# Attention scores in plain fp32, a third gather buffer, and cached values summed on TensorE, in a one-layer hybrid step on eight cores

**Trace summary.** The page is one execution under the profiler, slowest core; times in us unless marked ns, Lnnn a source line. Parts: engine busy times, 40 slices in busy tenths (PEclk is TensorE's granted clock), DMA queues, the critical chain, the costliest instruction groups (busy, mean ns, idle before and its releaser), DMA issues.

```text
span 272.4 us, 4098 instructions; the slowest of 8 cores (265.5 to 272.4 us)
## 1 busy us (share of the span) xinstructions
PE 244.5 (90%) x1589; PEld 228.8 (84%) x1589; DVE 203.3 (75%) x323; ACT 125.2 (46%) x172; POOL 64.8 (24%) x38
## 2 busy tenths in 40 slices
PE   8598699999999999999994999996999499999970
PEld 8497589899998889989992989883999499999970
DVE  0689799965989279979669949999369995686325
ACT  3693855337345356354103197603771129073430
POOL 0066033321605014603534012042005101000002
PEclk9799799999999999999997999997999779999995
DMA  6978717225040228360666201402432615099002
GB/s 169 297 258 284 268 33 237 85 77 168 5 152 0 77 30 290 87 224 0 166 176 201 86 0 36 121 22 77 96 136 85 180 45 154 2 259 378 5 2 78
DMA packets 12291, 34.37 MB, mean 126 GB/s; under 512 B 2288, under 2 KB 4208, under 8 KB 12272
## 3 DMA queue, kind: packets, MB, share of 16 engines
q1 hardware_dynamic: 9968, 25.72, 29.8%
q0 software_dynamic: 2304, 8.39, 11.1%
HBM read 33.02 MB, written 1.08 MB: 125 GB/s over the span
## 4 chain that ended last, share of the span: by engine, by line
PE 53%; DVE 22%; DMA 11%; issue 6%; ACT 4%; SPq 2%; DVEq 0%; ACTq 0%
PE ps L1130 8%; DMA xraw<-in_xT 7%; PE ps L1131 7%; PE ps L1132 7%; PE ps L1156 5%; PE ps L1276 5%; PE ps L1208 5%; PE ps L1255 4%; PE ps L1183 4%; DMA cbuf<-in_cache_a_k,index 3%; DVE yc L854 3%; PE ps L1229 3%; PE ps L1246 3%; DVE yc L843 2%; DVE full L795 2%
## 5 line engine op out<-in xcount | busy, mean ns | idle before, releaser
L1130 PE MATMUL ps<-xh,wh 128*128 128x342 f32 x216 | 72.5, 336 | 3.5 <-DVE full L795 3.5
L1131 PE MATMUL ps<-xl,wh 128*128 128x342 f32 x216 | 70.1, 325 | 0.0
L1132 PE MATMUL ps<-xh,wl 128*128 128x342 f32 x216 | 70.0, 324 | 0.0
L1130 PEld LDWEIGHTS ps<-xh,wh 128*128 128x128 f32 x216 | 41.7, 193 | 5.9 <-issue 5.8
L1131 PEld LDWEIGHTS ps<-xl,wh 128*128 128x128 f32 x216 | 41.7, 193 | 0.4 <-issue 0.2
L1132 PEld LDWEIGHTS ps<-xh,wl 128*128 128x128 f32 x216 | 41.7, 193 | 0.0
L506 POOL TENSOR_TENSOR wl<-wraw,wh 128x1024 fp32r<-128x1024 f32 x9 | 25.4, 2825 | 57.6 <-ACT wh L560 57.5
L1208 PEld LDWEIGHTS ps<-xo,wraw 128*128 128x128 f32 x192 | 23.4, 195 | 1.4 <-issue 1.4
L1208 PE MATMUL ps<-xo,wraw 128*128 128x130 f32 x192 | 24.1, 279 | 0.0
L623 ACT ACTIVATE E<-E,negmax 128x1024 f32<-128x1024 f32 x12 | 13.8, 1149 | 15.6 <-DVE negmax L818 15.6
L795 DVE TENSOR_TENSOR full<-ps,rstd 128x342 f32<-128x342 f32 x36 | 17.9, 506 | 3.9 <-PE ps L1132 3.3
(11 more groups left out here) (207 smaller groups left out, 469.2 us busy)
## 6 DMA issues: line engine op xcount, KB each, us to landing
wraw<-in_w_in SPq DMA_DIRECT2D x23, 512.0 KB, 5.1
xraw<-in_xT SPq DMA_DIRECT2D x8, 513.0 KB, 12.1
wo_raw<-in_w_out SPq DMA_DIRECT2D x8, 512.0 KB, 8.9
x_own<-in_x_own SPq DMA_DIRECT2D x1, 520.0 KB, 20.8
out_y<-yg SPq DMA_DIRECT2D x2, 260.0 KB, 2.2
restart<-in_c_restart SPq DMA_DIRECT2D x1, 513.0 KB, 4.5
wraw_first<-in_w_in SPq DMA_DIRECT2D x1, 512.0 KB, 22.2
mask<-in_c_mask_a SPq DMA_DIRECT2D x1, 512.0 KB
```

The lines of the kernel that those rows point to most:

```text
L1130: pe.matmul(out, wh[i][:, k, :], xh[:, k, cols], start=start, stop=False)
L1131: pe.matmul(out, wh[i][:, k, :], xl[:, k, cols], start=False, stop=False)
L1132: return pe.matmul(out, wl[i][:, k, :], xh[:, k, cols], start=False, stop=stop)
```

**Starting point.**

| what | value |
|---|---|
| median of 3 runs | 273.58 us (272.46 to 276.89) |
| the profiled execution, its own time | 274.58 us |
| span of its slowest core (the one profiled) | 272.4 us |
| spans of all cores | 265.5 to 272.4 us |
| TensorE matmul busy | 244.5 us (90%) |
| VectorE busy | 203.3 us (75%) |
| ScalarE busy | 125.2 us (46%) |
| GpSimd busy | 64.8 us (24%) |
| granted TensorE clock, mean of this core | 0.951 |

**Computes.**

```python
def diff_attn_prompt(q, k, v, lam):          # one block of 128 queries is one core's
    sc = jnp.einsum("bqhcd,bkhcd->bhcqk", qblk, k) * DK_A ** -0.5   # 4 heads x 2, 32 deep
    p = jax.nn.softmax(where(causal, sc, -inf), axis=-1)
    pd = p[:, :, 0] - lam * p[:, :, 1]
    return jnp.einsum("bhqk,bkhd->bqhd", pd, v)

def diff_attn_sample(q, k_new, v_new, k_past, v_past, lam):   # k_past, v_past: 4096 cached rows
    s_past = jnp.einsum("bqhcd,bkhcd->bhcqk", q, k_past) * DK_A ** -0.5
    p = jax.nn.softmax(jnp.concatenate([s_past, s_new], axis=-1), axis=-1)
    pd = p[:, :, 0] - lam * p[:, :, 1]
    return (jnp.einsum("bhqk,bkhd->bqhd", pd[..., :p_len], v_past)     # the sum that is moved
            + jnp.einsum("bhqk,bkhd->bqhd", pd[..., p_len:], v_new))
# dilated_sample (branch C) does the same over 3 x 128 cached rows, with 4 heads of 64.
```

**Patch.** Score matmuls read the projected keys and queries as they are, in plain fp32, with one matmul where three stood; the rounding and subtracting steps on ScalarE, GpSimd and VectorE are gone, and key tiles get two buffers of their own. The gathers use three buffers. The cached values are summed on TensorE: a chunk is four matmuls, each with 32 columns of weights (4 used, 28 zero) against 256 value columns, into four partition groups of one PSUM slot; VectorE adds that slot to an accumulator and picks the head's row at the end by a mask. The same is done once for branch C. The order of the steps is left as it is; the "kout" steps take the places of "ksplit", and gathers are issued one chunk earlier.

```diff
-RING_W, RING_F, RING_C = 3, 3, 2
+RING_W, RING_F, RING_C = 3, 3, 3
...
-    ("qa0", 0): [("ksplit", "ka0"), ("qsplit", 0)],
-    ("xb0", 0): [("par", 0)],
+    ("qa0", 0): [("kout", "ka0")],
+    ("xb0", 0): [("par", 0), ("gather", 2)],
...
-    ("gb2", 0): [("gate", "gb2"), ("gather", 9)],
+    ("gb2", 0): [("gate", "gb2"), ("gather", 10)],
...
-    ("xb3", 1): [("gather", 10), ("pv", 2), ("pv", 3), ("gatef", 2), ("svch", 1), ("svC", 0), ("lru1", 2)],
+    ("xb3", 1): [("gather", 11), ("pv", 2), ("pv", 3), ("gatef", 2), ("svch", 1), ("svC", 0), ("lru1", 2)],
...
-    if kind in ("own", "vturn", "turn", "pv", "coreT", "rep", "smax1", "smax2", "sden", "svsum", "sms", "ystat"):
+    if kind in ("svch", "svC", "own", "vturn", "turn", "pv", "coreT", "rep", "smax1", "smax2", "sden", "svsum", "sms", "ystat"):
...
-        KH, KL = at("KH", [P, S], F32R), at("KL", [P, S], F32R)
+        kfull = [at(f"kfull{i}", [P, TW]) for i in range(2)]
...
+        wpad = at("wpad", [P, PPP, 32])
...
+        epad = at("epad", [P, 4, 32])
+        byrow = at("byrow", [P, 32])
...
GpSimd:
                 elif i >= NCH + RING_C:
-                    pool.wait_ge(v_used, i - NCH - RING_C + 1)
+                    job_complete(pool, ("svch", i - NCH - RING_C))
...
                 if kind == "kch" and arg >= 1:
-                    gather(arg + 1)
-                if kind == "ksplit":
-                    pool.wait_ge(kh_done, K_SPLIT_NO[arg] + 1)
-                    pool.tensor_tensor(KL[:], full_of(arg)[:, 0:S], KH[:].bitcast(F32), ALU.subtract).then_inc(kl_done, 1)
+                    gather(arg + 2)
...
ScalarE:
-                    act.activation(KH[:], full_of(arg)[:, 0:S], ACT.Copy).then_inc(kh_done, 1)
-                if kind == "qsplit":
-                    evacuated(act, ("own", Q_TILES[arg]))
-                    act.activation(QH[:, arg, :], qf[:, arg, :], ACT.Copy).then_inc(qh_done, 1)
...
VectorE:
             def sum_exps():
+                dve.memset(wpad[:], 0.0)
+                dve.memset(epad[:], 0.0)
+                dve.tensor_reduce(byrow[:], ident[:].rearrange("p (g n) -> p n g", n=32), AX, ALU.add)
                 dve.wait_ge(sexp_done, 1)
...
-                dve.tensor_tensor(wa[:], sc[:, :, 0:HCA:2], sc[:, :, 1:HCA:2], ALU.add)
+                dve.tensor_tensor(wpad[:, :, 0:HA], sc[:, :, 0:HCA:2], sc[:, :, 1:HCA:2], ALU.add).then_inc(wpad_done, 1)
...
             def value_chunk(c):
...
-                link(dve.tensor_tensor(by_head, by_head,
-                                       wa[:, CH * c:CH * (c + 1), :].unsqueeze(3).to_broadcast([P, CH, HA, W_BR // HA]), ALU.mult))
+                j = ("svch", c)
+                job_complete(dve, j)
                 if c == 0:
-                    ins = dve.tensor_tensor(vacc[:], v[:, 0:2, :], v[:, 2:4, :], ALU.add)
+                    ins = dve.tensor_copy(vacc[:, 0, :], bank(j, W_BR))
                 else:
-                    link(dve.tensor_tensor(vacc[:], vacc[:], v[:, 0:2, :], ALU.add))
-                    ins = dve.tensor_tensor(vacc[:], vacc[:], v[:, 2:4, :], ALU.add)
-                ins.then_inc(v_used, 1)
+                    ins = dve.tensor_tensor(vacc[:, 0, :], bank(j, W_BR), vacc[:, 0, :], ALU.add)
+                ins.then_inc(slot_read[SLOT[j]], 1)
...
TensorE:
-                        for q, key, start, stop in ((QH, KH, True, False), (QH, KL, False, False), (QL, KH, False, True)):
-                            for j, r in zip(js, rows):
-                                ins = pe.matmul(banks(j)[:, k0:k0 + 512], q[r:r + d, t, 0:P], key[r:r + d, k0:k0 + 512],
-                                                start=start, stop=stop)
+                        for j, r in zip(js, rows):
+                            ins = pe.matmul(banks(j)[:, k0:k0 + 512], qf[r:r + d, t, 0:P], full_of(n)[r:r + d, k0:k0 + 512],
+                                            start=True, stop=True)
...
+                if kind == "svch":
+
+                    i = NCH + arg
+                    if arg == 0:
+                        pe.wait_ge(wpad_done, 1)
+                    pe.wait_ge(c_in[i % RING_C], 16 * (i // RING_C + 1))
+                    slot_free(pe, js[0])
+                    for g in range(CH):
+                        ins = pe.matmul(ps[32 * g:32 * g + 32, BANK[js[0]], 0:W_BR], wpad[:, CH * arg + g, :], cbuf[i % RING_C][:, g, :],
+                                        start=True, stop=True)
+                    ins.then_inc(job_done, 1)
```

More of the change, by code:

```diff
@@ L67 @@
 V_ORDER = [n for n in BIG if n[0] == "v"]
-RING_W, RING_F, RING_C = 3, 3, 2
+FULL_ORDER = [n for n in BIG if n[0] in "vx"]
+RING_W, RING_F, RING_C = 3, 3, 3
 SUM_POOL, SUM_DVE = (0, 1, 3, 4), (2, 5, 6, 7)
@@ L76 @@
 AFTER = {
-    ("qa0", 0): [("ksplit", "ka0"), ("qsplit", 0)],
-    ("xb0", 0): [("par", 0)],
+    ("qa0", 0): [("kout", "ka0")],
+    ("xb0", 0): [("par", 0), ("gather", 2)],
     ("xb0", 1): [("sA", 0)],
-    ("qa1", 0): [("qsplit", 1), ("prob", 0), ("sA", 1), ("dg", 0), ("gather", 0), ("gather", 1)],
-    ("va0", 0): [("turn", 0), ("ksplit", "ka1"), ("rep", 0)],
+    ("qa1", 0): [("prob", 0), ("sA", 1), ("dg", 0), ("gather", 0), ("gather", 1)],
+    ("va0", 0): [("turn", 0), ("kout", "ka1"), ("rep", 0)],
     ("va0", 1): [("prob", 1), ("conv", 0)],
@@ L87 @@
     ("kc0", 2): [("sA", 3), ("kch", 2)],
-    ("qc0", 0): [("ksplit", "kc0"), ("qsplit", 2)],
+    ("qc0", 0): [("kout", "kc0")],
     ("xb1", 0): [("prob", 3), ("kch", 3)],
@@ L91 @@
     ("xb1", 2): [("turn", 3)],
-    ("qc1", 0): [("qsplit", 3)],
     ("kc1", 0): [("sC", 0), ("lru3", 0)],
@@ L95 @@
     ("kc1", 2): [("kch", 6)],
-    ("gb1", 0): [("ksplit", "kc1"), ("gate", "gb1")],
+    ("gb1", 0): [("kout", "kc1"), ("gate", "gb1")],
     ("xb2", 0): [("kch", 7), ("dg", 1)],
@@ L105 @@
     ("xb3", 0): [("sden", 0), ("vturn", "va1"), ("svch", 0)],
-    ("xb3", 1): [("gather", 10), ("pv", 2), ("pv", 3), ("gatef", 2), ("svch", 1), ("svC", 0), ("lru1", 2)],
-    ("xb3", 2): [("gather", 11), ("turn", 4), ("turn", 5), ("lru2", 2), ("rms", 0), ("svch", 2)],
+    ("xb3", 1): [("gather", 11), ("pv", 2), ("pv", 3), ("gatef", 2), ("svch", 1), ("svC", 0), ("lru1", 2)],
+    ("xb3", 2): [("gather", 12), ("turn", 4), ("turn", 5), ("lru2", 2), ("rms", 0), ("svch", 2)],
     ("ga0", 0): [("gate", "ga0")],
-    ("vc0", 0): [("gather", 12), ("lru3", 2), ("svch", 3)],
-    ("vc0", 1): [("gather", 13), ("conv", 3)],
+    ("vc0", 0): [("gather", 13), ("lru3", 2), ("svch", 3)],
+    ("vc0", 1): [("gather", 14), ("conv", 3)],
     ("ga1", 0): [("gate", "ga1"), ("coreT", 0), ("svch", 4)],
-    ("vc1", 0): [("gather", 14), ("vturn", "vc0"), ("gatef", 3), ("svch", 5), ("lru1", 3)],
-    ("vc1", 1): [("gather", 15), ("pv", 4), ("pv", 5), ("svch", 6), ("lru2", 3)],
+    ("vc1", 0): [("gather", 15), ("vturn", "vc0"), ("gatef", 3), ("svch", 5), ("lru1", 3)],
+    ("vc1", 1): [("pv", 4), ("pv", 5), ("svch", 6), ("lru2", 3)],
     ("vc1", 2): [("turn", 6), ("turn", 7), ("lru3", 3), ("svch", 7), ("woload", 0)],
@@ L195, in order_of @@
     return {a: i for i, (k, a) in enumerate([s for s in STEPS if s[0] == kind])}
-K_SPLIT_NO, Q_SPLIT_NO, GATE_NO = order_of("ksplit"), order_of("qsplit"), order_of("gate")
+GATE_NO = order_of("gate")
 PAR, ST_CONV, ST_H, GSUB, G_PRE, G_POST, QUARTER, LAMS = 0, 32, 44, 48, 49, 57, 65, 66
@@ L274, in build @@
         c_base = top[0]
-        cbuf = [at(f"cbuf{i}", [P, CH, W_BR]) for i in range(RING_C)]
+        cbuf = [at(f"cbuf{i}", [P, CH, W_BR]) for i in range(2)]
         c_end = top[0]
@@ L283, in build @@
         assert top[0] == c_end
+        cbuf.append(at("cbuf2", [P, CH, W_BR]))
         p_base = top[0]
         prod = at("prod", [P, CH, W_BR])
+        top[0] = p_base
+        wpad = at("wpad", [P, PPP, 32])
+        top[0] = p_base + 4 * CH * W_BR
         top[0] = p_base
@@ L316, in build @@
         qf = at("qf", [P, 4, OW])
-        QH, QL = at("QH", [P, 4, OW], F32R), at("QL", [P, 4, OW], F32R)
         sc = at("sc", [P, PPP, HCA])
@@ L336, in build @@
         rdn, coef = at("rdn", [P, NS]), at("coef", [P, NS])
-        wa, own_w = at("wa", [P, PPP, HA]), at("own_w", [P, 2, HA])
+        own_w = at("own_w", [P, 2, HA])
         own_f = at("own_f", [P, 2, 2])
@@ L367, in build @@
         c_in = [sem(f"c_in{i}") for i in range(RING_C)]
-        k_out, v_out, tail_out, misc_out, y_out = [sem(f"k_out{i}") for i in range(4)], sem("v_out"), sem("tail_out"), sem("misc_out"), sem("y_out")
+        k_out, v_out, tail_out, misc_out, y_out = [sem(f"k_out{i}") for i in range(4)], sem("v_out"), [sem(f"tail_out{i}") for i in range(4)], sem("misc_out"), sem("y_out")
         job_done = sem("job_done")
@@ L379, in build @@
         par_done, par_act = sem("par_done"), sem("par_act")
-        kh_done, kl_done, qh_done, ql_done = sem("kh_done"), sem("kl_done"), sem("qh_done"), sem("ql_done")
         exp_done, prob_done = sem("exp_done"), sem("prob_done")
@@ L386, in build @@
```

(104 more changed lines are left out.)

**Estimate beforehand.** TensorE was taken to bound the kernel nearly everywhere from 44 to 264 us, elsewhere waiting for VectorE. 3.6 + 9 + 6 - 11 = +7.6 us gave 281 us, 8 times in 10 between 272 and 290.

**Outcome.** The edit cost 3.6% of the run time.

The changed kernel takes 283.75 us (median of 4 runs, 281.96 to 285.02) where the kernel before took 273.02 us beside it: ratio 1.0363, 95% interval 1.0308 to 1.0418. The ratios here are taken over fast runs alone, so they are not exactly the quotient of the two medians. It is slower, by some 10.7 us. The profiled span is 283.2 us against 272.4 us, so the two traces differ by 10.8 us, and that is the amount to be found.

What follows compares the result with a forecast made beforehand.

Steps and rivals of the forecast that it cites:

- The stall: TensorE at the first sum, ahead of xb3's second third, waiting for weights: about 9 us idle instead of 3.3, +6 us.
- the zero fills: On the first sum's weights, ready at 183.5 us before: pushed back by about 1 us.
- The added work: Matmuls added on TensorE: +3.6 us for six score steps and +9 us for nine sums of cached values.
- Plain fp32 scores: Six score steps on TensorE: about 2.2 us each with row groups partly overlapped, against 1.60 us before, +3.6 us.
- Nine sums: Sums of cached values on TensorE: 1.0 us each with the four column groups partly overlapped, +9 us.
- The case for a faster kernel: Groups side by side (+4.5 us in all), stall staying at 3.3 us: 267 us; faster by over 2% given 0.12.
- The closed waits: TensorE waits ended by the third buffer and a less loaded VectorE, with most of a lower-clock cost: together -11 us.
- the idle 4.3 us between 122 and 149 us: TensorE idle there should end, as the third buffer starts the last key gather a chunk earlier.
- The wait of 3.5 us at 215.6 us: TensorE's wait there goes, as VectorE no longer multiplies and adds the cached values.
- a stretch of lower clock: Between 196 and 222 us a clock of 0.87 costs 3.4 us; most of that was to go.

**Why the prediction was right, and which of its terms were not.**

**The main cause is one wait on TensorE.** The first sum of cached values was put ahead of the second third of the projection tile xb3, and TensorE takes its steps in the order of the list. VectorE had the sum's weights ready only at 184.9 us, because its own list up to there (softmax, scan, convolution) left it busy for 22.1 of the 24 us from 163 to 187 us. So TensorE stood for 7.3 us with 24 projection matmuls ready behind the sum, and then ran most of these at 1.2 GHz (6.1 us in place of 3.8). With that one step moved some ten microseconds down the list, and every added matmul kept, the kernel took 274.99 us, 1.0029 times the kernel before as measured beside it (0.9987 to 1.0071), where the changed kernel has 1.0363.

**The direction and the time were right:** 281 us was forecast, 272 to 290, and 283.75 was measured. The stall was foreseen for the right reason; that the sum came so near was partly luck, as two of its terms were wrong in opposite ways.

**The stall was sized well.** The prediction saw it in the profile before: the matmuls behind the sum began at about 175.5 us, the weights came at 183.5, and the zero fills would add 1 us, so 9 us idle where 3.3 had been, +6 us. Measured were 8.8 us idle in that stretch. From the transposes just ahead of the sum to the last third of xb3 TensorE took 5.3 us more, lower clock included and sums left out. The zero fills cost another 1.0 us just ahead of that, where TensorE waits for VectorE's sums of the exponentials (1.46 us, where it was 0.49). Together +6.3 us. The idle time alone rose by 5.5 us. The clock was not a term of the prediction, and it nearly cancelled: the projection matmuls behind the stall took 2.3 us more (6.1 in place of 3.8), and the recurrence matmuls further on, which had run at the lower clock before, about 1.6 us less.

**The added work was put too high.** Plain fp32 scores were to cost +3.6 us, at 2.2 us a score step with its two row groups partly overlapped, and cost six times 0.33, 2.0 us: a step takes 1.92 us. Nine sums were to cost +9 us at 1.0 us each; at full clock one of cached values takes 0.57 us, and in the timeline all nine take 5.4 us (2.0 up to the last third of xb3, 1.7 in each of the two parts behind it). The case for a faster kernel that the prediction gave had 0.5 us for a sum, which is near.

**The closed waits failed.** The prediction took -11 us for waits that the third buffer and the lighter load of VectorE would end; the traces show about -3.4 us. Two steps of it broke.

- The third buffer was to end the idle 4.3 us between 122 and 149 us, and it did. But the next operand was late as well: a load of projection weights that was issued at 136.07 us and landed 9.1 us later held ScalarE, which holds the convolution back, then VectorE and the gate slots. TensorE waited 1.7 us for the split weights and 1.6 us for a slot, with smaller waits beside them, and of the closed wait only about 1 us was gained. Undoing the buffer alone took 283.36 us, the same time within the intervals. With the store ahead of that load moved out of its way, so that the load went earlier, the kernel took 283.3 us: then the gather of keys landed 12.7 us after its issue and was late again. With the first sum moved, and with the values back on VectorE, the buffer stayed and TensorE waited 4.3 and 3.8 us for those weights.
- The wait of 3.5 us at 215.6 us, for a copy on VectorE that frees a PSUM slot, was to go with VectorE's load, and with it a stretch of lower clock. 2.2 us of the wait stayed. The multiplying and adding ahead of the copy are gone, but each sum on TensorE takes one of the four slots that go round, so the projection step behind it gets the next slot, whose copy stands one step later on VectorE: behind the scan (4.5 us) and the convolution (2.6 and 1.3 us), at 224.81 us, where the copy that frees the slot it had before ran at 219.78 us and ended 3.0 us before TensorE came to that step. This is read from the kernel's slot table and the traces; no run changed the slots alone. With the better clock behind it, 2.4 us came back between 200 and 231 us, not 6.9.

So the sum, +7.6 us, was near 10.8 us because added work that was put 5.2 us too high and closed waits that were put 7.6 us too high partly cancelled. By the measured terms it reads 2.0 + 5.4 + 6.3 - 3.4 = 10.3 us, and the other 0.5 us lie in steps that the prediction did not count.

**Where VectorE's saved work went.** VectorE's busy time fell from 203.3 to 174.7 us, and little of it came back, because behind 187 us TensorE was the engine that set the pace: it was idle for only 2.9 of the 88 us from 187 to 275 us. With the values alone put back on VectorE the kernel took 275.58 us (ratio 1.0011, 0.9975 to 1.0048), which can't be told from the 274.99 us of the kernel with the first sum moved: with the stall gone, moving the sums to TensorE costs about what it saves.

What stays open: apart from the one store and the gathers issued a chunk later, no run changed the order of loads and gathers, and none changed the slots alone, so whether more than 3.4 us could have come back is not known.

**What to carry to other kernels.**

When work moves from a late engine to one that walks its list in order, look at the first moved step: find when its operand is ready on the late engine and when the other engine gets there, and move the step behind work that is ready, by at least that distance. Price a freed engine by the waits that it ends last in, not by its busy time, and before you count a wait as gained look for the next operand due at the same place, above all where two transfers share the same DMA engines. Count also the buffer that a moved step takes on its new engine: where result slots go round in a fixed order, it shifts which copy the steps behind it wait for.

**What the runs showed of the hardware.**

Four plain fp32 matmuls with 32 weight columns each, into four partition groups of one PSUM slot, took 0.57 us for 256 columns; at the 1.68 ns a column of the recurrence matmuls (3.46 us for six of 342) one alone would be 0.43 us and four in a row 1.72 us, so they ran in part side by side, 3.0 times as fast as one after the other. Two row groups of scores gained less: four matmuls of 512 columns took 1.92 us against 3.44 us in a row, a factor of 1.8. The Trainium skill, "TensorE: Matmul & The Clock Gate", section "Part 3: Packing small matmuls — row/col tiling", describes this and states 2.38 times for three column tiles. The trace agrees with side-by-side work, here with four tiles and a factor of 3.0; three were not run.

A gather issued by GpSimd and a load issued by SyncE were both slower where they overlapped more: in the changed kernel a 512 KB weight load issued 4.0 us behind a 512 KB gather took 9.1 us to land (the median of its 23 such loads is 5.0 us) and the gather 7.2 us at most; with the load issued 1.0 us behind the gather they took 11.9 and 12.7 us. The Trainium skill, "DMA: Bandwidth & Descriptors", section "Issuing engines are not separate DMA queues", says that DMAs started by different engines run on the same 16 DMA engines and interleave. Both runs agree with that; no run took one of these two transfers away.

After the wait of 7.3 us the granted clock was 0.78 of full speed between 187 and 196 us. Matmuls of 342 columns stood 0.285 us apart there up to 191 us, the level of 1.2 GHz, and 0.16 us apart from then on. With the first sum moved and the wait gone the granted clock was 1.00 in that stretch.
